# Loading the first third of the modulation weights uncast, and the late ones into another place

### What is the reference?

```python
# per batch element: x (2048, 1024), ctx (256, 1024); D = 1024
mx = silu(c) @ w_ada + b_ada                 # w_ada (1024, 6144) f32
sm_x, cm_x, gm_x, sf_x, cf_x, gf_x = split(mx, 6)   # mc likewise from c_ctx
hc = rms_norm(ctx, g_pre_mix) * (1 + cm_c) + sm_c
hx = rms_norm(x, g_pre_mix) * (1 + cm_x) + sm_x
p = hx @ w_in                                # (1024, 2840): u_f 256, z 768, xBC 1792, dt 24
xbc = silu(conv_rows(xBC, conv_w, conv_b))   # 7 taps; also for ctx
y = ssd_scan(forward) + flip(ssd_scan(backward)) + xs * d_skip
y = rms_norm(y * silu(z), g_ssd)
x = x + gm_x * rms_norm(concat(fourier_mix(u_f), y) @ w_out, g_post_mix)
h2 = rms_norm(x, g_pre_ffn) * (1 + cf_x) + sf_x
x = x + gf_x * rms_norm((silu(h2 @ w_gate) * (h2 @ w_up)) @ w_down, g_post_ffn)
```

### What was edited?

The first third of w_ada is loaded by SyncE's queue as eight row blocks of 128 x 2048 in float32, four buffers deep, behind x tiles 0 to 3, with tiles 4 and 5 between blocks 1 and 2; VectorE casts each block, TensorE multiplies it into columns of its own in PSUM, and one reduction adds the eight partial results. Tiles 6 and on are loaded behind them, and ScalarE squares tiles 6 to 9 after the first two groups are normalized. VectorE's work in the front and in the first ten items is put in another order. The late blocks of w_ada are loaded into the place of z_tok, their first load standing behind that of the ninth chunk of w_in on GpSimd, and are used every fourth item from (14, 3). The convolution of item (20, 4) moves from VectorE to TensorE. The z projection of tile 15 and GpSimd's first product of the scan run ahead of the barrier `proj_over`.

```diff
@@ -173,6 +173,7 @@
         ssq0 = M.alloc([NCH], F32)
+        mod32 = M.alloc([32], F32)
 
@@ -185,7 +186,8 @@
         z_tok = M.alloc([16, 768], BF16)
-        wa = [Arena(arena, ARENA, base=M.top + 8192 * t).alloc([8, 512], BF16) for t in range(4)]
+        wa32 = [Arena(arena, ARENA, base=M.top + 8192 * t).alloc([2048], F32) for t in range(4)]
+        wa16 = Arena(arena, M.top, base=off_uT).alloc([8, 2048], BF16)
         off_xbcBC = M.top
@@ -198,7 +200,7 @@
         mark_c = M.top
-        wa2 = [Arena(arena, ARENA, base=M.top + 8192 * t).alloc([8, 512], BF16) for t in range(2)]
+        wa2 = [Arena(arena, off_xbcBC, base=off_zcm + 8192 * t).alloc([8, 512], BF16) for t in range(2)]
         xt = [M.alloc([D], F32) for _ in range(4)]
@@ -208,7 +210,8 @@
         accv = [M.alloc([8, 64], F32) for _ in range(2)]
-        junkx = Arena(arena, off_xbcBC, base=off_zcm).alloc([D], BF16)
+        mark_p = M.top
+        junkx = YfT[:, 0, 0:D]
 
@@ -228,8 +231,9 @@
         hlU = MDt.alloc([NCH, 48], BF16)
-        acsT_hl = MDt.alloc([T], BF16)
-        uT_hl = MDt.alloc([T], BF16)
+        MDs = Arena(arena, off_xbcBC, base=off_zcm + 16384)
+        acsT_hl = MDs.alloc([T], BF16)
+        uT_hl = MDs.alloc([T], BF16)
 
@@ -238,7 +242,7 @@
         tmpS = MD.alloc([768], F32)
-        xw = [MD.alloc([768], BF16) for _ in range(2)]
+        xw = [Arena(arena, ARENA, base=mark_p).alloc([768], BF16), MD.alloc([768], BF16)]
 
@@ -295,6 +299,7 @@
         ada = signal("pe_ada")
+        wa_c = signal("dve_wada_cast")
         modv = signal("dve_mod")
@@ -407,12 +412,12 @@
 
-        by_dve = [n for n in conv_items if n >= 15 and (items[n][1] == 2 or (items[n][1] == 4 and 14 <= items[n][0] < 21))]
+        by_dve = [n for n in conv_items if n >= 15 and (items[n][1] == 2 or (items[n][1] == 4 and 14 <= items[n][0] < 20))]
         by_pe = [n for n in conv_items if n not in by_dve]
 
-        late = {n: c - 14 for n, (c, g) in enumerate(items) if c >= 14 and g == 4}
+        late = {items.index((14, 3)) + 4 * q: q for q in range(8)}
         atok_at = items.index((11, 3))
@@ -458,10 +463,6 @@
 
-        def pool_ada(pool):
-            for t in range(4):
-                pool.dma_start(out=wa[t], in_=wada_v[:, :, t * 512:(t + 1) * 512]).then_inc(*wa_ld[t].landed(t))
-
         def pool_rstd(pool, i):
@@ -479,13 +480,13 @@
             if q == 0:
-                pool.wait_ge(*dft_ps.at(7))
+                pool.wait_ge(*dts_a.at("wstt"))
+                pool.wait_ge(*hlT_a.at(1, 1))
             if q >= 2:
         def pool_front(pool):
-            pool_ada(pool)
             for p in range(3):
@@ -501,10 +502,8 @@
                     pool.dma_start(out=wz_hi, in_=win_v[:, :, 768:1024]).then_inc(*wz_ld.landed("hi"))
-                if p >= 10:
-                    pool_ada_late(pool, p - 10)
-            pool_ada_late(pool, 6)
-            pool_ada_late(pool, 7)
+                if p >= 8:
+                    pool_ada_late(pool, p - 8)
 
@@ -539,9 +538,14 @@
         def pool_scan(pool):
+            pool.wait_ge(*dft_ps.at(7))
             pool.memset(hB[1], 0.0).then_inc(*h0.inc("bwd"))
+            pool.wait_ge(*xtok_a.at(order_b[0]))
+            pool_xw(pool, order_b[0], 1, 0)
+            proj_over(pool)
             for n, cc in enumerate(order_b):
-                pool_xw(pool, cc, 1, n % 2)
+                if n > 0:
+                    pool_xw(pool, cc, 1, n % 2)
             for cc in (0, 1):
@@ -646,18 +650,29 @@
             pool_front(pool)
-            proj_over(pool)
             pool_scan(pool)
 
+        def sp_tile(sp, i):
+            if i >= 4:
+                sp.wait_ge(*xsc.at(i - 4))
+            sp.dma_start(out=xt[i % 4], in_=src_tile(i)).then_inc(*x_ld[i % 4].landed(i))
+
         def sp_x(sp):
             sp.dma_start(out=cols, in_=cols_d).then_inc(*small.landed())
-            for i in range(NCH):
-                if i >= 4:
-                    sp.wait_ge(*xsc.at(i - 4))
-                sp.dma_start(out=xt[i % 4], in_=src_tile(i)).then_inc(*x_ld[i % 4].landed(i))
+            for i in range(4):
+                sp_tile(sp, i)
+            for k in range(8):
+                if k >= 4:
+                    sp.wait_ge(*wa_c.at(k - 4))
+                sp.dma_start(out=wa32[k % 4], in_=wada_v[:, k, 0:2048]).then_inc(*wa_ld[k % 4].landed(k))
+                if k == 1:
+                    sp_tile(sp, 4)
+                    sp_tile(sp, 5)
+            for i in range(6, NCH):
+                sp_tile(sp, i)
 
@@ -747,9 +762,12 @@
             pe.wait_ge(*scal.at("silu"))
-            for t in range(4):
-                pe.wait_ge(*wa_ld[t].at(t))
-                pe_ada_cols(pe, wa[t], PB(2), 8 * t).then_inc(*ada.inc(t))
+            for k in range(8):
+                pe.wait_ge(*wa_c.at(k))
+                for j in range(16):
+                    ins = pe.matmul(PB(2)[:, 32 * k + 2 * j:32 * k + 2 * j + 2], lhsT=wa16[:, k, j * 128:(j + 1) * 128], rhs=scT[:, k, :],
+                                    start=True, stop=True)
+                ins.then_inc(*ada.inc("front", k))
 
@@ -953,6 +971,8 @@
                     pe.wait_ge(*zev.at(i + 1, half))
+                else:
+                    pe.wait_ge(*pevac_a.at(*items[[m for m in by_pe if 2 + m % 2 == bank][-1]]))
                 for k in range(8):
@@ -990,8 +1010,8 @@
                     pe_btok(pe, n + 2)
-                if n < 16:
-                    pe_z(pe, 15 - n)
+                if n < 15:
+                    pe_z(pe, 14 - n)
             pe.wait_ge(*zev.at(0, 1))
@@ -1231,6 +1251,7 @@
             pe_proj(pe)
+            pe_z(pe, 15)
             proj_over(pe)
@@ -1297,10 +1318,12 @@
             act.activation(out=flat(scT), in_=c2_col, func=AF.Silu).then_inc(*scal.inc("silu"))
-            for i in range(10):
+            for i in range(6):
                 act_square(act, i)
             act_hx(act, 1)
+            for i in range(6, 10):
+                act_square(act, i)
             for n in range(len(items)):
@@ -1316,12 +1339,12 @@
                     act_xtok(act, xtok_at[n - 1])
+                if n in (2, 5, 8):
+                    act_hx(act, n // 3 + 2)
                 if n in (2, 5):
                         act_square(act, i)
-                if n in (2, 5, 8):
-                    act_hx(act, n // 3 + 2)
             for outs_ in conv_outs[len(items):]:
@@ -1395,6 +1418,7 @@
         def act_scan(act):
+            act_z(act, 15)
             act_btok(act, 0)
@@ -1403,8 +1427,8 @@
                     act.activation(out=hinB(cc - 2), in_=hB[(n - 1) % 2], func=AF.Identity).then_inc(*hin.inc(cc, 1))
-                if n < 16:
-                    act_z(act, 15 - n)
+                if n < 15:
+                    act_z(act, 14 - n)
             act_hin(act, 2)
@@ -1514,10 +1538,13 @@
 
-            dve.wait_ge(*ada.at(3))
-            ps, b = cols2(PB(2)[:, 0:16], 0)
+            dve.wait_ge(*ada.at("front", 7))
+            dve.tensor_reduce(out=mod32, in_=PB(2)[:, 0:256].rearrange("p (k n) -> p n k", k=8), axis=mybir.AxisListType.X,
+                              op=ALU.add).then_inc(*modv.inc("sum"))
+            dve.wait_ge(*modv.at("sum"))
+            ps, b = cols2(mod32[:, 0:16], 0)
             dve.tensor_tensor(out=smcol, in0=ps, in1=b, op=ALU.add)
-            ps, b = cols2(PB(2)[:, 16:32], 1)
+            ps, b = cols2(mod32[:, 16:32], 1)
             dve.tensor_tensor(out=acol, in0=ps, in1=b, op=ALU.add).then_inc(*modv.inc("cm"))
@@ -1556,14 +1583,22 @@
             dve.wait_ge(*consts.at("ident"))
-            for c in chunks[:3]:
-                dve_diag(dve, c)
-            for i in range(8):
+            for i in range(4):
                 dve_xs(dve, i)
+            dve_diag(dve, chunks[0])
+            for k in range(8):
+                dve.wait_ge(*wa_ld[k % 4].at(k))
+                dve.tensor_copy(out=wa16[:, k, :], in_=wa32[k % 4]).then_inc(*wa_c.inc(k))
+                if k == 1:
+                    dve_xs(dve, 4)
+                    dve_xs(dve, 5)
+                elif k in (2, 3):
+                    dve_diag(dve, chunks[k - 1])
+                elif 4 <= k < 7:
+                    for h in range(4 * k - 16, 4 * k - 12):
+                        dve.tensor_scalar(out=Dsk[:, h, :], in0=ident, scalar1=dsk_bc[:, h:h + 1], scalar2=None, op0=ALU.mult)
             dve.wait_ge(*scal.at("silu"))
             dve.tensor_copy(out=scB, in_=scT[:, :, 0:1].to_broadcast([128, 8, 128])).then_inc(*scal_v.inc("spread"))
-            for h in range(12):
-                dve.tensor_scalar(out=Dsk[:, h, :], in0=ident, scalar1=dsk_bc[:, h:h + 1], scalar2=None, op0=ALU.mult)
             dve_ada(dve)
@@ -1602,9 +1637,8 @@
                         dve_acs(dve)
-                    elif n == 21:
+                    elif n == 22:
                         dve_hl(dve)
-                    elif n == 22:
                         dve_fold(dve)
@@ -1619,15 +1653,19 @@
```

(16 more changed lines are left out.)

### What did one profiled run look like?

How to read it: one execution, slowest core, us unless ns; L and a number is a source line. 1 busy time by engine, 2 the same in 40 slices (tenths; PEclk the granted TensorE clock), 3 DMA queues, 4 the chain that set the end, 5 groups by cost and what they waited for, 6 DMA issues and landing times.

```text
span 1064.8 us, 18097 instructions; the slowest of 8 cores (1052.9 to 1064.8 us)
## 1 busy us (share of the span) xinstructions
PE 934.9 (88%) x5821; PEld 477.6 (45%) x5886; DVE 501.4 (47%) x853; ACT 399.4 (38%) x762; POOL 324.5 (30%) x423
## 2 busy tenths in 40 slices
PE   1288989999989887777888899999999989999997
PEld 1144545455446545444434444444434434444443
DVE  3244266378887679998577422211021621121043
ACT  2255243246537658778577411111021211111021
POOL 6111110101124578896566311120113211220111
PEclk9999999999989999999899999999989999999999
DMA  9944462978930000014633655554537684886402
GB/s 207 209 95 122 41 80 48 167 90 110 126 77 11 2 2 4 3 31 78 134 102 117 80 72 74 72 74 67 79 58 99 156 143 62 112 112 103 70 40 118
DMA packets 103391, 91.71 MB, mean 86 GB/s; under 512 B 21608, under 2 KB 92712, under 8 KB 103176
## 3 DMA queue, kind: packets, MB, share of 16 engines
q0 software_dynamic: 91280, 55.63, 41.0%
q1 hardware_dynamic: 12024, 34.94, 10.3%
HBM read 137.40 MB, written 8.78 MB: 137 GB/s over the span
## 4 chain that ended last, share of the span: by engine, by line
PE 66%; DVE 10%; issue 8%; DMA 8%; ACT 4%; POOL 3%; DVEq 1%; ACTq 0%; POOLq 0%; SPq 0%
PE ps L1173 13%; PE ps L1166 13%; PE ps L1212 10%; PE ps L805 8%; DMA arena<-w_ada 5%; PE ps L832 4%; PE ps L957 4%; PE ps L1228 4%; DVE arena L1583 2%; DVE arena L1803 2%; DMA arena<-w_up 2%; PE ps L892 1%; ACT arena L1373 1%; ACT arena L1445 1%; DVE arena L1745 1%
## 5 line engine op out<-in xcount | busy, mean ns | idle before, releaser
L1173 PE MATMUL ps<-arena 128*128 128x512 bf16 x690 | 166.7, 382 | 3.6 <-DMA arena<-w_up 2.9
L1859 DVE TENSOR_TENSOR arena<-arena,ps 128x512 bf16<-128x512 bf16 x88 | 60.5, 687 | 227.7 <-PE ps L1173 227.7
L1166 PE MATMUL ps<-arena 128*128 128x512 bf16 x690 | 165.1, 379 | 1.8 <-DVE arena L1838 1.0
L1475 ACT ACTIVATE arena<-ps 128x512 bf16<-128x512 f32 x88 | 52.6, 598 | 243.7 <-PE ps L1166 243.7
L805 PE MATMUL ps<-arena 128*128 128x512 bf16 x512 | 123.2, 387 | 3.0 <-DVE arena L1598 2.7
L1212 PE MATMUL ps<-arena 128*128 128x512 bf16 x517 | 117.9, 385 | 4.1 <-DVE arena L1875 2.4
L1173 PEld LDWEIGHTS ps<-arena 128*128 128x128 bf16 x704 | 69.2, 98 | 87.0 <-issue 4.9
L1166 PEld LDWEIGHTS ps<-arena 128*128 128x128 bf16 x704 | 68.8, 98 | 84.2 <-issue 2.3
L1583 DVE SCALAR_TENSOR_TENSOR arena<-arena 128x512 f32<-128x512 bf16 x108 | 81.1, 751 | 11.6 <-DVE arena L1583 0.5
L1212 PEld LDWEIGHTS ps<-arena 128*128 128x128 bf16 x528 | 52.0, 99 | 69.7 <-issue 10.3
L603 POOL DMA_DIRECT2D arena<-w_gate x22 | 20.1, 914 | 200.6 <-PE ps L1173 188.4
(11 more groups left out here) (192 smaller groups left out, 1456.7 us busy)
## 6 DMA issues: line engine op xcount, KB each, us to landing
arena<-x SPq DMA_DIRECT2D x32, 512.0 KB, 4.3
arena<-w_ada POOLq DMA_DIRECT2D x12, 1024.0 KB, 13.8
arena<-w_gate POOLq DMA_DIRECT2D x22, 512.0 KB, 8.2
arena<-w_up POOLq DMA_DIRECT2D x22, 512.0 KB, 10.1
arena<-w_down POOLq DMA_DIRECT2D x44, 256.0 KB, 4.3
out<-arena SPq DMA_DIRECT2D x16, 512.0 KB, 2.6
arena<-w_in POOLq DMA_DIRECT2D x16, 256.0 KB, 6.0
arena<-dftc SPq DMA_DIRECT2D x8, 256.0 KB, 3.9
```

Source lines behind the costliest of these rows:

```text
L1166: ins = pe.matmul(PB(gb), lhsT=wgs[n % 2][:, k, fi * 128:(fi + 1) * 128], rhs=h2T[:, k, tok0:tok0 + 512], start=(k == 0), stop=(k == 7))
L1173: ins = pe.matmul(PB(ub), lhsT=wus[n % 2][:, k, fi * 128:(fi + 1) * 128], rhs=h2T[:, k, tok0:tok0 + 512], start=(k == 0), stop=(k == 7))
L1475: act.activation(out=sg[tg], in_=PB(0 if tg == 0 else 2), func=AF.Silu).then_inc(*sgl.inc(hh, fc, tg))
L1859: dve.tensor_tensor(out=hT[:, fc, tg * 512:(tg + 1) * 512], in0=sg[tg], in1=PB(1 if tg == 0 else 3), op=ALU.mult).then_inc(*hid.inc(hh, fc ...
```

### How long did it take before?

| what | value |
|---|---|
| median of 3 runs | 1072.06 us (1069.99 to 1101.43) |
| the profiled execution | 1066.39 us, span 1064.8 us |
| spans of the 8 cores | 1052.9 to 1064.8 us, mean granted clock 0.981 to 0.989 |
| PE busy | 934.9 us (88%) |
| DVE, ACT, POOL busy | 501.4, 399.4, 324.5 us |
| chain that ended last | PE 66%, DVE 10%, issue 8%, DMA 8%; DMA arena<-w_ada alone 5% |
| L1583 (a tap on DVE, 128x512) | 751 ns each |
| L832 (conv matmul, 128x512) | x266, 64.5 us |

### What happened to the run time?

Run time went down by 1.1%.

The changed kernel takes 1059.72 us, the median of 4 runs (1058.14 to 1060.39); the ratio to the kernel before is 0.9892, 95% interval 0.9867 to 0.9917, or 11.6 us of 1071. Of the four runs of the kernel before, two (1101.43 and 1197.13 us) fell in the chip's slower state, with a lower granted clock on some cores, and all ratios here leave such runs out. The profiled execution took 1058.14 us, 8.25 us less than that of the kernel before; its cores span 1047.5 to 1056.5 us.

The account below looks back on a forecast made before the run. It took the front's wait for w_ada and TensorE's wait for VectorE's chain at the projection's end as bounds; 6 - 1.5 + 4.5 + 3.4 - 1.6 + 3 + 1 = 14.8, so 15 us of 1072: 1057 us, range 1048 to 1066.

Parts of the forecast that it names:

- the new front: Up to the early items: a 6 us gain, 1.5 us back for late squares, and 4.5 us from VectorE's new order.
- Early items: First projection items: VectorE's new order takes 4.5 of the 6.0 us that convolution matmuls waited for its copies.
- case for the other side: Whole kernel: memory-bound reads land the last block at 51 us, casts and squares add 6 us, stalls only move; 1075 us.
- The load: Front: uncast at 3.1 against 8.3 us per MB, w_ada's last block lands near 43 us; gain 6 us.
- The late squares: Front: ScalarE squares tiles 6 to 9, landing late, ahead of item 0; 1.5 us goes back.
- The casts: Front: the last block's cast and the sum of partial results add at most 3 us.
- Late w_ada: Later projection items: loads start long before use, so the 3.4 us wait goes.
- the moved convolution: Later projection items: one convolution moves to TensorE, nearly full there, and costs 1.6 us.
- The end: Projection's end: z tile 15 fills the 3.3 us wait for the last gate vector; gain 3 us.
- the clock: A clock that falls less, counted with the projection's end; gain 1 us.

### Why the prediction failed at the early items, and why its total came near

It was forecast that the kernel would take 1057 us, 15 us less, within 1048 to 1066. It takes 1059.72 us, and the ratio of 0.9892 is worth 11.6 us.

The main cause of the outcome: the new front, which was to bring 9 of the 15 us, brings nothing that the runs can show. It wins 3.8 us up to the first projection item (item 0) and loses 5.3 us in the first sixteen items. With the whole front put back as it was, and all else changed, the ratio was 0.9898 against 0.9892, so that 10.9 of the 11.6 us come without it, from the late work. There VectorE's split of the decay sums moved behind a copy (put back alone, its stage grew by 2.5 us and the time, by the ratios, by 3.4 us), z tile 15 went ahead of the barrier (put back, with GpSimd's first product, the backward scan grew by 2.1 us and the time by 2.9 us), and the gap between the last convolution and the first state of the scan shrank from 8.2 to 4.2 us. The intervals of these two ratios overlap that of the changed kernel, so what each is worth in time is known to a few us only; that the waits and stages moved is seen in the traces.

- **Early items: the step that failed.** VectorE's new order was to take 4.5 us of the 6.0 us that convolutions waited for its copies. It did take those waits, and made two new ones of 3.4 us each, with slow matmuls behind them: the stage from item 0 to the dt matmuls went from 65.95 to 71.25 us. The change had ScalarE normalize a group before it squares the next one's tiles, and VectorE scale two of those tiles ahead of a padding copy. So the copy waited for the scalings, they for GpSimd's two operations on each tile's sum of squares, and these for the squares. With only these scalings (two tiles, in each of two groups) moved behind the copy, the stage took 60.60 us, 5.35 less than before the change, and the kernel 7.8 us less than the changed one (ratio 0.9819): the 4.5 us were there to be had. The prediction looked at VectorE's order alone and did not follow what its first operation would wait for in ScalarE's new order. Its case for the other side, that the new order only moves the stalls, named what happened.
- **The load: too high, and for a wrong reason.** The last block was to land near 43 us and item 0 to gain 6 us. The last block's cast started at 46.65 us and item 0 gained 3.8 us. The price of 8.3 against 3.1 us per MB counted bytes written. Counted as read, with a cast transfer taking two bytes for each written, core 0 read 8.20 + 3.35 = 11.55 MB from 10 to 46 us before and 11.03 + 0.44 = 11.47 MB after: 321 and 319 GB/s. The core read no faster after the change. What item 0 gained is explained by less data ahead of it: up to the last block 15.1 MB were read before (50.9 us) and 13.4 MB after (46.6 us), as most of x tiles 6 to 11 moved behind it. This is read from the two traces; no run had the load alone changed, and with the old front put back the same block landed 2.1 us later than in the kernel before. The Trainium skill, DMA: Bandwidth & Descriptors, section Measured, gives some 358 GB/s for each core when both cores of a memory domain stream. The 320 GB/s here, with all eight cores loading, lie below it; they fit a limit on what is read, and do not prove one.
- **The late squares: right in size.** 1.5 us were to go back because tiles 6 to 9 are squared late, ahead of item 0. They held back nothing ahead of item 0. But VectorE scaled tiles 6 and 7 ahead of item 1's copy, and a convolution waited 1.8 us: the same fault as in the early items.
- **The casts.** They were put at 3 us at most, with the sum. A cast of 128x2048 took 1.23 us, the reduction 0.43 us.
- **Late w_ada: held.** The 3.4 us wait is gone. The stage to the last convolution went from 160.25 to 161.00 us; it now has in it 1.6 us of the convolution moved to TensorE and 1.7 us of the last gate's matmuls. With both the convolution and the late uses put back, it took 160.0 us and not 157.7, as TensorE waited 2.0 us for VectorE: most of what the moved convolution costs TensorE, it saves in waiting.
- **The end: held in size.** 4 us with the clock was forecast. The gap shrank by 4.0 us and the scan by 1.8 us, of which 1.7 us are those gate matmuls, now further ahead: 4.1 us. z tile 15 was to fill the gap. It does, but the gap is 4.2 us with it or without it; put back, it cost 2.1 us in the scan. Which move closed the rest of the gap is open, as either was enough alone.
- **Not priced: the decay sums.** The move from behind item 21 to behind item 22 looked like tidying. It took away a 2.7 us wait, and the stage went from 23.70 to 19.60 us. That row stood in the waits of the kernel before (2.7 us for the copy L1598) and was passed over. It made good part of what the early items lost. That the total lies near the forecast is luck: a term that was left out offset one that failed.
- The last stage, from the first scores of the forward scan to the end, differs by 1.5 us, and between kernels with the same code there it lay between 683.6 and 687.0 us; nothing is read into it.

The waits of the changed kernel named ScalarE's evacuation as what ended them. The source shows that this convolution waits for VectorE's copy and for an evacuation two items back, done at 63.7 us; the copy began at 73.32 us, and the run with the scalings moved settled it. The Trainium skill, Perfetto Trace Analysis, section Optimization Strategy, advises to find the semaphore that blocks and to check the source for the dataflow; this case agrees, as the named engine ended at 74.06 us, just before the 74.26 us at which the convolution began, and was not waited for.

### What carries over to other kernels?

On an engine that works in order, ask of each operation that a change puts ahead of another what it waits for, through every engine, and in the new order of those engines: four scalings of 0.75 us cost this kernel 7.8 us. When a queue casts, count the bytes that a load reads too, and not only those it writes. Go through all of TensorE's waits in the stages that a diff touches, also for moves of one line: one of them took away a wait of 2.7 us here.

### What did the hardware show that was not expected?

- A core read at the same rate whether or not most of its load was cast: 321 GB/s before and 319 after, from 10 to 46 us on core 0 with all eight cores loading, though the written bytes differ (228 against 306 GB/s).
- A wait of 3.4 us costs more than itself. The seven matmuls behind it took 3.09 us against 1.69 us without the wait. The granted clock was 0.50, the lower of its two levels, from 74 to 77 us, right behind the wait, and 0.83 from 80 to 100 us, where the second wait fell; with the scalings moved it was 1.00 in all of that time.
- The share of the engines' time per MB of a queue is no fixed price. The casting queue took 8.3 us per written MB in the first 60 us before, and 13.1 after, beside a fuller uncast queue (18.4% for 0.84 MB). The three first w_in blocks, issued by 4.4 us, landed 46.2 us after issue at the median; before, when they stood behind the cast w_ada blocks, it was 48.7 us.
